# Running the first projection over half its depth while two modulation parts still load, in a hybrid diffusion block on one Trainium2 core

## The chip, the cores and the metric

The kernel is one program on one core of a Trainium2 chip. The metric is device time in microseconds; the kernel before takes 964.35 us (median of 3 runs, 964.07 to 964.42).

## The reference, cut to what matters

One layer over 384 tokens (128 context tokens, 256 latent tokens) of width 1024. The start of the layer is what this case is about:

```python
mod = (silu(cond) @ w_ada + b_ada)                 # 1024 -> 6 * 1024, for two conditionings
sh1, sc1, g1, sh2, sc2, g2 = split(mod, 6)
h = rmsnorm(x, g_norm1) * (1 + sc1) + sh1          # every feature has its own scale and shift
u = h @ w_in                                       # 1024 -> 7 * 1024
b_c, c_c, v_c, x_r, g_r, m_a, m_b = split(u)
y_a = (b_c * conv(c_c * v_c)) @ w_conv_out
x_c = conv4(x_r) + rnn_conv_b                      # four taps along the tokens
r, i = sigmoid(heads(x_c) @ w_gate_a + b), sigmoid(heads(x_c) @ w_gate_x + b)   # both directions
a = exp(-8 r softplus(-lam)); h_f, h_b = scans(a, sqrt(1 - a^2) * i * x_c)
y_b = ((h_f + h_b) * gelu(g_r)) @ w_rnn_out
x = x + g1 * ((sigmoid(m_a) * y_a + sigmoid(m_b) * y_b) @ w_o)
x = x + g2 * moe(rmsnorm(x, g_norm2) * (1 + sc2) + sh2)    # 32 experts, top 2 of one group
```

## The kernel before, in words

**Tiling.** Features lie on the partitions, in 8 blocks of 128 (`KD = 8`); the 384 tokens are the columns. Weights come in chunks of 512 output columns over the full depth of 1024, 2 MB each, into a ring of 4 slots (`ring`, `SLOTS = 4`). One list, `chunks`, is the order in which SyncE issues them (line 562); a chunk waits until the one 4 places ahead of it has been used (`wait_chunk_used`). A second list, `stream`, is the order of all PSUM tiles: tile n lies in bank n modulo 8, and may be opened only when tile n - 8 has been read (`open_tile`).

**Split products.** Each projection is computed in three passes of a rounded format: a weight quarter (128 output columns by full depth, `QUART` = 1024 numbers in each partition) is split into a high part, which ScalarE rounds (line 1255, `feed`), and a low part, which is the difference (line 475, `write_lo`). The pairs lie in `subs`, which has room for 3 quarters (`SUBS = 3`). The activations `h_hl` are split in the same way, one block k at a time: VectorE scales and shifts a block (line 1692), ScalarE rounds it (line 1309), VectorE subtracts (line 1685, `split_lo`, semaphore `h_ready`). A tile is then 24 matmuls, low weight by high h, high by low, and high by high (lines 884 to 886).

**The start.** The modulation is 12 chunks of `w_ada`. Parts 0 and 1 are the shifts `sh1` of blocks 0 to 3 and 4 to 7, parts 2 and 3 the scales `sc1` of the same blocks. Each part has a product in rows (`ada_rows`, line 820), a copy by ScalarE (line 1268), and a product that turns rows into columns (`ada_columns`, line 830). The normalised rows of x are transposed into 8 tiles (`xT`, line 809). Chunks come in the order part 0, 1, 2, 3, then `("xr", 0)`. VectorE waits for all four parts before it scales the first block. TensorE then runs `first_project`: the high parts of three quarters for each k as it comes (lines 864 and 865), their low parts (line 869), and then the fourth quarter by `project`. Between these TensorE runs matmuls on constants (line 904), whose result nobody reads. The low parts of the first three quarters are written by VectorE (`first_lo`), all later ones by GpSimd (`lo_p`).

**After it.** `W_IN` is TensorE's order: chunk `("xr", 0)`, the gate products of heads 0 and 1 (item `0`, line 896), chunk `("xr", 1)`, chunks `("c", 0)` and `("v", 0)`, the gates of heads 2 and 3 (item `1`), and so on. ScalarE and VectorE have orders of their own, written by hand: ScalarE copies xr tile h out of its bank (`copy_xr`, lines 1320 and 1321; there are two buffers, so tile h waits for the convolution of tile h - 2) and then feeds the quarter three places ahead; `gate_sigmoids` (line 1333), `gate_exps` (lines 1349 and 1354) and `gate_roots` (line 1359) follow at set places. VectorE does `conv_rnn(h)` (lines 1705 and 1709), `decay_rates` (lines 1721 to 1735), `gate_inputs` (lines 1745 to 1748), `scans` (lines 1754 to 1771) and `conv_grid` (lines 1782 to 1792). Before, `gate_inputs(0)` stands between convolutions 3 and 4; the roots of batch 0 stand between copies 5 and 6 on ScalarE. `conv_grid(0)` reads the four v tiles, and the gates of heads 2 and 3 need the banks of these tiles.

After the mixer come the router and 32 experts, whose weights go through the same ring and four more slots.

Of the kernel before, what the change touches and what calls it, by code (L numbers as in the profile page):

```python
# [34 lines left out]
P = 128  # L35
# [5 lines left out]
def layer_program(nc, x_prompt, x_sample, state_rnn, c, c_ctx, w_ada, b_ada, g_norm1, g_norm2, w_in,  # L41
# [71 lines left out]
    def add_gates(b):  # L113
        for h in (2 * b, 2 * b + 1):
            for d in range(2):
# [11 lines left out]
    START = [("par", 0), ("par", 1), ("adaR", 0), ("xT", 0), ("xT", 1), ("xT", 2), ("xT", 3), ("adaR", 1),  # L127
             ("adaC", 0), ("xT", 4), ("xT", 5), ("xT", 6), ("xT", 7), ("adaR", 2), ("adaC", 1),
             ("adaC", 2), ("adaR", 3), ("adaC", 3)]
    stream += START  # L130
    chunks += [("ada", j) for j in range(4)]
    ADA_AFTER = {("v", 0): 4, ("b", 0): 5, ("g", 0): 6, ("c", 1): 7, ("v", 1): 8, ("b", 1): 9, ("g", 1): 10,
                 ("ma", 0): 11}
    for item in W_IN:
        if isinstance(item, int):
            add_gates(item)
        else:
            add_chunk(*item)
# [24 lines left out]
    with ExitStack() as ctx:  # L163
# [158 lines left out]
        first_lo = sem("first_lo_by_vector")  # L322
# [130 lines left out]

        def wait_sub_free(eng, q):

            if q >= SUBS:
                wait_quarter_used(eng, q - SUBS)
# [6 lines left out]
        def wait_split(eng, q):  # L464

            if q < SUBS:
                eng.wait_ge(first_lo, q + 1)
            else:
                eng.wait_ge(lo_p, q - SUBS + 1)

        def write_lo(eng, q, done):

            src, pair = quarter(q)
            eng.wait_ge(hi_ready, q + 1)
            eng.tensor_tensor(pair[:, 1], src, pair[:, 0].bitcast(F32), ALU.subtract).then_inc(done, 1)  # L475
# [4 lines left out]
        def wait_chunk_used(eng, n):  # L480
# [3 lines left out]
            elif n < NSPLIT:  # L484
                if SPLIT.index(n) == 0:
                    wait_split(eng, SUBS - 1)
# [168 lines left out]
        def _(eng):  # L655
# [30 lines left out]
            for q in range(SUBS, NQ):  # L686
                write_lo(eng, q, lo_p)
# [103 lines left out]
        def _(eng):  # L791
# [63 lines left out]
            def first_project(kind, x):  # L855

                tiles = [open_tile((kind, m)) for m in range(SUBS)]
                pairs = [quarter(quarter_of(kind, m))[1] for m in range(SUBS)]
                for k in range(KD):
                    eng.wait_ge(h_ready, k + 1)  # L860
                    for m in range(SUBS):
                        if k == 0:
                            eng.wait_ge(hi_ready, m + 1)
                        eng.matmul(tiles[m][:, 0:T], pairs[m][:, 0, k, :], x[:, 1, k, :], start=(k == 0), stop=False)
                        eng.matmul(tiles[m][:, 0:T], pairs[m][:, 0, k, :], x[:, 0, k, :], start=False, stop=False)
                for m in range(SUBS):
                    wait_split(eng, m)
                    for k in range(KD):
                        mm = eng.matmul(tiles[m][:, 0:T], pairs[m][:, 1, k, :], x[:, 0, k, :],
                                        start=False, stop=(k == KD - 1))  # L870
                    mm.then_inc(tile_done, 1)
                project(kind, 0, x, range(SUBS, CT))
# [33 lines left out]
            spare = N_OF[("adaR", 2)] % BANKS  # L906
            assert spare == N_OF[("xr", SUBS)] % BANKS
            for name, number in START:
                if (name, number) == ("adaC", 3):
                    constants(spare, 1)  # L910
                start_work[name](number)
                if (name, number) == ("adaC", 2):
                    constants(spare, 1)
            constants(spare, 4)
            for n, item in enumerate(W_IN):
# [4 lines left out]
                else:  # L920
                    if n == 0:
                        first_project(item[0], h_hl)
# [308 lines left out]
        def _(eng):  # L1231
# [13 lines left out]
            fed = [0]  # L1245
# [48 lines left out]
            eng.wait_ge(mean_ready, 1)  # L1294
            eng.activation(stat[:, 0, 2, :], stat[:, 0, 1, :], ACT.Sqrt).then_inc(rms_ready, 1)
# [5 lines left out]
            for name, number in START[2:]:  # L1301
                if name == "xT":
                    ps, free = tile(("xT", number))
                    eng.activation(xTr[:, number, :], ps[:, 0:T], ACT.Copy).then_inc(free, 1)
                elif name == "adaR":
                    ada_copy(number)
            for k in range(KD):
                eng.wait_ge(h_whole, k + 1)
                eng.activation(h_hl[:, 0, k, :], xTr[:, k, :], ACT.Copy).then_inc(act_hi, 1)
                if 1 <= k <= SUBS:  # L1310
                    feed(k - 1)
# [49 lines left out]
            def copy_c(half):  # L1361
                for m in range(CT):
# [244 lines left out]
        def _(eng):  # L1607
# [27 lines left out]

            eng.wait_ge(ssq_ready, TT)
# [3 lines left out]
            for t in range(TT):  # L1640
                eng.tensor_scalar(xs[:, t, :], x_in_rows[:, t, :], stat[:, 0, 0, t:t + 1], None, ALU.mult)\
                    .then_inc(xs_ready, 1)
                if t == 1:
                    copy_params()
# [29 lines left out]
            for j in range(4):  # L1674
                ada_columns(j)
            for j in range(4):
                wait_read(eng, ("adaC", j))
            for cnd in range(2):
                last = eng.scalar_tensor_tensor(out=A1[:, :, cnd], in0=mod[:, KD:2 * KD, cnd], scalar=1.0,
# [568 lines left out]
```

## Time and profile before

| what | value |
|---|---|
| median of 3 runs | 964.35 us |
| the profiled execution's own time | 964.56 us |
| span of its trace | 962.6 us |
| TensorE busy | 887.6 us (92%) |
| VectorE busy | 595.6 us (62%) |
| GpSimd busy | 301.0 us (31%) |
| ScalarE busy | 283.4 us (29%) |

The span runs from the first to the last instruction; the profiled execution's own time is 1.96 us more. PE is TensorE, DVE VectorE, ACT ScalarE, POOL GpSimd, SP SyncE. PE is busy more than 85% of most stretches, so a gain or a loss at the start is carried on only if nothing later swallows it. Times below are counted from the first instruction.

### The profile page before, as it was taken

The numbers are of one execution on the slowest core, as the hardware profiler recorded it, in microseconds if no ns is written. First come the engines' busy times: TensorE is split into PE (matmuls) and PEld (weight loads), VectorE is DVE, ScalarE is ACT, GpSimd is POOL, SyncE is SP. The second block draws the span as 40 slices with busy tenths as digits, with TensorE's granted clock in tenths as the row PEclk, the third lists the DMA queues.
The fourth block names the chain that finished last, engine by engine and source line by source line (L and its number), as shares of the span: only waits on it lengthen the run. The fifth ranks groups of instructions, "written<-read, shape, count | busy, mean of one in ns | idle before, by whom it ended". The sixth has DMA issues, their size and how long they took to land.

```text
span 962.6 us, 12626 instructions
## 1 busy us (share of the span) xinstructions
PE 887.6 (92%) x4502; PEld 551.5 (57%) x4502; DVE 595.6 (62%) x987; ACT 283.4 (29%) x499; POOL 301.0 (31%) x232
## 2 busy tenths in 40 slices
PE   3998999999999999999899999998989889989895
PEld 1688987888899999855334443433433333433331
DVE  2589976596502542235367777775767657767677
ACT  4474373736233432011212121211111111212122
POOL 0046626354455545122213313321222221313100
PEclk9999999999999999999999999999999999999998
DMA  9962545463654348535789999999999999999992
GB/s 344 356 243 92 180 173 177 173 233 125 221 210 174 119 136 294 196 155 218 311 326 411 416 416 413 419 422 393 415 390 417 392 402 390 411 396 406 401 422 82
DMA packets 61866, 285.70 MB, mean 297 GB/s; under 512 B 6879, under 2 KB 11263, under 8 KB 47476
## 3 DMA queue, kind: packets, MB, share of 16 engines
q1 hardware_dynamic: 58212, 278.63, 74.8%
q0 software_dynamic: 2480, 3.11, 1.1%
q10 hardware_dynamic: 1120, 3.24, 0.9%
q8 instruction: 34, 0.56, 0.2%
q14 instruction: 20, 0.16, 0.0%
HBM read 286.80 MB, written 3.19 MB: 301 GB/s over the span
## 4 chain that ended last, share of the span: by engine, by line
PE 57%; DMA 25%; DVE 10%; ACT 3%; issue 2%; SPq 1%; POOL 0%; DVEq 0%; ACTq 0%
DMA ring<-in_w 16%; PE bank L1106 9%; PE bank L884 8%; PE bank L885 8%; PE bank L886 8%; PE bank L1121 7%; PE bank L952 4%; DMA slot<-in_w 4%; DMA gate_w<-in_w 3%; PE bank L1107 2%; PE bank L1083 2%; PE bank L820 2%; DVE xcy L1709 1%; DMA cp<-modulation_rows 1%; PE bank L1061 1%
## 5 line engine op out<-in xcount | busy, mean ns | idle before, releaser
L475 POOL TENSOR_TENSOR subs<-ring,subs 128x1024 fp32r<-128x1024 f32 x69 | 175.8, 2555 | 213.8 <-ACT subs L1255 213.8
L884 PE MATMUL bank<-h_hl,subs 128*128 128x384 f32 x488 | 166.5, 341 | 7.1 <-POOL subs L475 4.1
L885 PE MATMUL bank<-h_hl,subs 128*128 128x384 f32 x488 | 164.2, 337 | 0.0
L886 PE MATMUL bank<-h_hl,subs 128*128 128x384 f32 x488 | 164.2, 336 | 0.0
L2050 DVE TENSOR_TENSOR lru<-bank,cp 128x512 f32<-128x512 f32 x186 | 116.2, 677 | 58.6 <-PE bank L1083 58.6
L1106 PE MATMUL bank<-ring,x_T 128*64 128x512 f32 x256 | 116.7, 596 | 10.0 <-DMA ring<-in_w 4.2
L1107 PE MATMUL bank<-ring,x_T 128*64 128x512 f32 x256 | 118.6, 604 | 0.0
L2059 DVE TENSOR_TENSOR hg<-hg,lru 128x512 f32<-128x512 f32 x186 | 116.6, 679 | 0.0
L671 POOL COPY idx<-lists 64x1 uint32 (+1 forms) x31 | 5.5, 179 | 304.8 <-PE bank L1061 300.2
L1106 PE MATMUL bank<-slot,x_T 128*64 128x512 f32 x192 | 89.3, 606 | 11.3 <-DMA slot<-in_w 6.3
L884 PEld LDWEIGHTS bank<-h_hl,subs 128*128 128x128 f32 x488 | 91.7, 188 | 13.6 <-issue 9.6
L1255 ACT ACTIVATE subs<-ring 128x1024 fp32r<-128x1024 f32 x72 | 76.1, 1060 | 68.9 <-PE bank L886 68.9
L1547 ACT ACTIVATE lru<-bank 64x512 f32<-64x512 f32 x32 | 19.0, 594 | 248.7 <-PE bank L1107 248.7
L885 PEld LDWEIGHTS bank<-h_hl,subs 128*128 128x128 f32 x488 | 91.8, 188 | 0.5
L886 PEld LDWEIGHTS bank<-h_hl,subs 128*128 128x128 f32 x488 | 91.7, 188 | 0.0
L1107 PE MATMUL bank<-slot,x_T 128*64 128x512 f32 x192 | 89.6, 608 | 0.0
L2077 DVE SCALAR_TENSOR_TENSOR xcy<-bank,weight_col,lru 64x256 f32<-64x256 f32 x64 | 37.3, 662 | 68.2 <-ACT lru L1547 64.6
L1106 PEld LDWEIGHTS bank<-ring,x_T 128*64 128x64 f32 x256 | 32.7, 136 | 69.1 <-issue 65.7
L684 POOL COPY weight_col<-slot_weight 64x1 f32 (+1 forms) x32 | 67.7, 2118 | 3.2 <-DVE slot_weight L2106 3.2
L1540 ACT ACTIVATE y_hl<-bank 64x512 fp32r<-64x512 f32 x62 | 36.7, 592 | 106.9 <-PE bank L1123 106.2
L1083 PE MATMUL bank<-y_hl,token_oh 128*128 128x512 f32 x186 | 59.5, 428 | 0.0
L1106 PEld LDWEIGHTS bank<-slot,x_T 128*64 128x64 f32 x192 | 24.8, 138 | 58.7 <-issue 57.0
(248 smaller groups left out, 1516.9 us busy)
## 6 DMA issues: line engine op xcount, KB each, us to landing
ring<-in_w SPq DMA_DIRECT2D x40, 2048.0 KB, 28.0
slot<-in_w SPq DMA_DIRECT2D x30, 2048.0 KB, 28.5
ring<-in_w_in SPq DMA_DIRECT2D x14, 2048.0 KB, 8.1
ring<-in_w_ada SPq DMA_DIRECT2D x12, 2048.0 KB, 8.8
gate_w<-in_w SPq DMA_DIRECT2D x10, 2048.0 KB, 29.0
ring<-in_w SPq DMA_DIRECT2D x16, 1024.0 KB, 30.7
slot<-in_w SPq DMA_DIRECT2D x12, 1024.0 KB, 31.5
ring<-in_w_rnn_out SPq DMA_DIRECT2D x2, 2048.0 KB, 8.4
```

The source lines that it names most:

```text
L475: eng.tensor_tensor(pair[:, 1], src, pair[:, 0].bitcast(F32), ALU.subtract).then_inc(done, 1)
L684: eng.tensor_copy(weight_col[:, s:s + 1], slot_weight[:, bass.ds(e, 1)]).then_inc(weight_cols, 1)
L884: eng.matmul(ps[:, 0:T], pair[:, 1, k, :], x[:, 0, k, :], start=(k == 0), stop=False)
L885: eng.matmul(ps[:, 0:T], pair[:, 0, k, :], x[:, 1, k, :], start=False, stop=False)
L886: mm = eng.matmul(ps[:, 0:T], pair[:, 0, k, :], x[:, 0, k, :], start=False, stop=(k == KD - 1))
L1083: eng.matmul(bank[SPREAD[b % 3]][:, :], token_oh[s % 2][:, t * P:(t + 1) * P], y_hl[:, half, :], start=True, stop=True).then_inc(spread_do ...
L1106: eng.matmul(ps[HALF:P, :], x_T[:, k, :], w1_k[:, k, :], start=(k == 0), stop=(k == KD - 1))
L1107: mm = eng.matmul(ps[0:HALF, :], x_T[:, k, :], w3_k[:, k, :], start=(k == 0), stop=(k == KD - 1))
L1121: eng.matmul(ps[0:HALF, :], zT_buf[:, j * HALF:(j + 1) * HALF], w[:, j, 0:CW], start=(j == 0), stop=(j == JF - 1))
L1255: eng.activation(pair[:, 0], src, ACT.Copy).then_inc(hi_ready, 1)
L2050: eng.tensor_tensor(y_gated[:, b % 3, :], bank[SPREAD[b % 3]][:, :], G2[:, 0 if t == 0 else 1, half * CW:(half + 1) * CW], ALU.mult).then_ ...
L2059: eng.tensor_tensor(rows, rows, y_gated[:, b % 3, :], ALU.add).then_inc(added, 1)
```

## The change

Six edits, all in the first eighth of the span:

1. The chunks come as part 0, part 2, `("xr", 0)`, part 1, part 3. With parts 0 and 2 blocks 0 to 3 of h can be scaled; blocks 4 to 7 need parts 1 and 3.
2. `first_project` works on all four tiles of the chunk, over depth 0 to 3 first and depth 4 to 7 after; between its matmuls stand the row and column products of parts 1 and 3. `subs` is cut into six halves of quarters for it; the seventh and eighth reuse the first two, after `half_used`.
3. All low parts are GpSimd's: eight halves for the first chunk (`write_half_lo`), then quarters 4 and on.
4. `("xr", 1)` comes ahead of the gate products of heads 0 and 1.
5. ScalarE copies all xr tiles before `gate_sigmoids(0)`, and three c tiles before `gate_roots(0)`; VectorE does all eight convolutions before `gate_inputs(0)`.
6. The parameters are copied, and the silu taken, before the root of the first norm. Of the matmuls on constants two are left.

```diff
-    W_IN = [("xr", 0), 0, ("xr", 1), ("c", 0), ("v", 0), 1, ("b", 0), ("g", 0), 2, ("c", 1), ("v", 1), 3,
+    W_IN = [("xr", 0), ("xr", 1), 0, ("c", 0), ("v", 0), 1, ("b", 0), ("g", 0), 2, ("c", 1), ("v", 1), 3,
...
-    stream += START
-    chunks += [("ada", j) for j in range(4)]
+    START = [("par", 0), ("par", 1), ("adaR", 0), ("adaR", 2), ("xT", 0), ("xT", 1), ("xT", 2), ("xT", 3),
+             ("adaC", 0), ("adaC", 2), ("xT", 4), ("xT", 5), ("xT", 6), ("xT", 7)]
+    stream += START + [("adaR", 1), ("adaC", 1), ("adaR", 3), ("adaC", 3)]
+    chunks += [("ada", 0), ("ada", 2), ("xr", 0), ("ada", 1), ("ada", 3)]
...
+        def half_quarter(r):
+            m, k0 = r % CT, (KD // 2) * (r // CT)
+            part = r % (2 * SUBS)
+            cols = slice((part % 2) * (QUART // 2), (part % 2 + 1) * (QUART // 2))
+            return slot_k(C_OF[("xr", 0)])[:, k0:k0 + KD // 2, m * P:(m + 1) * P], \
+                subs[:, part // 2, :, cols].rearrange("p x (k n) -> p x k n", k=KD // 2)
...
+        def write_half_lo(eng, r):
+            src, pair = half_quarter(r)
+            eng.wait_ge(hi_ready, r + 1)
+            eng.tensor_tensor(pair[:, 1], src, pair[:, 0].bitcast(F32), ALU.subtract).then_inc(lo_p, 1)
...
-            for q in range(SUBS, NQ):
-                write_lo(eng, q, lo_p)
+            for r in range(2 * CT):
+                write_half_lo(eng, r)
+            for q in range(CT, NQ):
+                write_lo(eng, q)
...
+            def first_project(x):
+                K2 = KD // 2
+                def high_parts(k):
+                    eng.wait_ge(h_ready, k + 1)
+                    for m in range(CT):
+                        r = CT * (k // K2) + m
+                        if k == 0:
+                            open_tile(("xr", m))
+                        if k % K2 == 0:
+                            eng.wait_ge(hi_ready, r + 1)
+                        ps, pair = bank[N_OF[("xr", m)] % BANKS], half_quarter(r)[1]
+                        eng.matmul(ps[:, 0:T], pair[:, 0, k % K2, :], x[:, 1, k, :], start=(k == 0), stop=False)
+                        eng.matmul(ps[:, 0:T], pair[:, 0, k % K2, :], x[:, 0, k, :], start=False, stop=False)
+                def low_parts(r):
+                    ps, pair = bank[N_OF[("xr", r % CT)] % BANKS], half_quarter(r)[1]
+                    eng.wait_ge(lo_p, r + 1)
+                    for j in range(K2):
+                        k = K2 * (r // CT) + j
+                        mm = eng.matmul(ps[:, 0:T], pair[:, 1, j, :], x[:, 0, k, :], start=False, stop=(k == KD - 1))
+                    return mm
+                for k in range(K2):
+                    if k == K2 - 1:
+                        ada_rows(1)
+                    high_parts(k)
+                low_parts(0)
+                ada_columns(1)
+                low_parts(1)
+                ada_rows(3)
+                low_parts(2)
+                low_parts(3).then_inc(half_used, 1)
+                ada_columns(3)
+                for k in range(K2, KD):
+                    high_parts(k)
+                for m in range(CT):
+                    low_parts(CT + m).then_inc(tile_done, 1)
...
+            ada_copy(0)
+            ada_copy(2)
+            for k in range(4):
+                copy_xT(k)
+            half_hi(0)
+            copy_xT(4)
+            h_hi(0)
+            half_hi(1)
+            copy_xT(5)
+            half_hi(2)
+            copy_xT(6)
+            h_hi(1)
+            half_hi(3)
+            copy_xT(7)
+            h_hi(2)
+            half_hi(4)
+            h_hi(3)
+            half_hi(5)
+            ada_copy(1)
+            ada_copy(3)
+            half_hi(6)
+            half_hi(7)
+            h_hi(4)
+            h_hi(5)
+            feed(CT)
+            h_hi(6)
+            h_hi(7)
...
-            copy_xr(2)
-            copy_xr(3)
+            for h in range(2, KD):
+                copy_xr(h)
             gate_sigmoids(0)
             gate_exps(0)
-            copy_xr(4)
-            copy_xr(5)
+            copy_c(0, range(0, 3))
             gate_roots(0)
-            copy_xr(6)
-            copy_xr(7)
-            copy_c(0)
+            copy_c(0, range(3, CT))
...
-            for q in range(SUBS):
-                write_lo(eng, q, first_lo)
...
-            conv_rnn(2)
-            conv_rnn(3)
+            for h in range(2, KD):
+                conv_rnn(h)
             gate_inputs(0)
-            for h in range(4, KD):
-                conv_rnn(h)
             scans(0)
```

On VectorE the loop over the blocks of h is now in two halves, each behind its own two parts of the modulation.

## Rows read from the trace of the kernel before

**Rows 1.** Chain that ended last, 112 to 130 us: start, us, what.

```profile
124.67 0.34 DVE cp L1783
...
125.06 1.57 PE bank L896 x4
```

**Rows 2.** The same chain, 150 to 160 us.

```profile
155.40 0.42 DVE xcy L1806
```

**Rows 3.** Stretch 50.5 to 125 us: PE, PEld, DVE, ACT, POOL busy (instructions), clock, DMA.

```profile
50.50:125.00 74.50, 68.58 (x369) 61.22 (x367) 72.60 (x82) 41.34 (x69) 42.80 (x16) 1.00 0.51 176
```

**Rows 4.** Chunk issues by SyncE from 4.9 to 6 us, and their landing.

```profile
L562 SPq DMA_DIRECT2D ring<-in_w_ada x2: 582/2656/4731, 4.9 to 5.5; - x2
DMA to landing us min/median/max: 14.3/16.7/19.1
```

**Rows 5.** The first issue of a chunk, from 4 to 4.9 us.

```profile
L562 SPq DMA_DIRECT2D ring<-in_w_ada x1: 425/425/425, 4.5 to 4.5; - x1
DMA to landing us min/median/max: 9.3/9.3/9.3
```

**Rows 6.** TensorE in order of time: start, us, line, shapes [idle before].

```profile
16.09 3.64 PE L820 MATMUL bank<-ring,cvec 128*32 128x512 f32 x16 [6.54 <-ACT cvec L1299]
...
21.87 1.92 PE L820 MATMUL bank<-ring,cvec 128*32 128x512 f32 x16
...
33.30 1.02 PE L830 MATMUL bank<-selc,xcy 128*128 128x2 f32 x8
...
54.03 0.41 PE L884 MATMUL bank<-h_hl,subs 128*128 128x384 f32 x1 [1.43 <-POOL subs L475]
...
58.27 4.06 PE L896 MATMUL bank<-xcy,gate_w 128*128 128x387 f32 x12
```

**Rows 7.** VectorE in order of time.

```profile
35.01 1.25 DVE L1692 TENSOR_SCALAR hg<-hg,A,mod 128x128 f32<-128x128 f32 x4
36.34 0.56 DVE L1685 TENSOR_TENSOR h_hl<-hg,h_hl 128x384 fp32r<-128x384 f32 x1
...
44.33 3.49 DVE L475 TENSOR_TENSOR subs<-ring,subs 128x1024 fp32r<-128x1024 f32 x3
50.51 0.48 DVE L1705 TENSOR_SCALAR xcy<-xrp,pT 128x387 f32<-128x387 f32 x1 [2.69 <-ACT xrp L1321]
51.03 5.95 DVE L1709 SCALAR_TENSOR_TENSOR xcy<-xrp,pT,xcy 128x387 f32<-128x387 f32 x3
56.91 0.47 DVE L1705 TENSOR_SCALAR xcy<-xrp,pT 128x387 f32<-128x387 f32 x1
57.41 1.94 DVE L1709 SCALAR_TENSOR_TENSOR xcy<-xrp,pT,xcy 128x387 f32<-128x387 f32 x3
59.27 2.33 DVE L1721 TENSOR_SCALAR sp<-sp 128x16 f32<-128x16 f32 x1
...
66.64 0.48 DVE L1705 TENSOR_SCALAR xcy<-xrp,pT 128x387 f32<-128x387 f32 x1
```

**Rows 8.** GpSimd in order of time, 50 to 62 us.

```profile
51.51 5.06 POOL L475 TENSOR_TENSOR subs<-ring,subs 128x1024 fp32r<-128x1024 f32 x2 [49.05 <-ACT subs L1255]
58.84 5.04 POOL L475 TENSOR_TENSOR subs<-ring,subs 128x1024 fp32r<-128x1024 f32 x2 [2.28 <-ACT subs L1255]
```

**Rows 9.** GpSimd by form: one product over 512 columns.

```profile
L703 POOL TENSOR_TENSOR cp<-hg,mod_sb 128x512 f32<-128x512 f32 x6 | 7.6, 1269 | 42.8 <-DVE hg L1897 35.0 <-DVE xcy L1916 7.8
```

**Rows 10.** ScalarE in order of time, gates of heads 0 and 1, and copy 7.

```profile
60.96 1.28 ACT L1333 ACT_TABLE_LOAD   x1
...
66.83 1.28 ACT L1349 ACT_TABLE_LOAD   x1 [0.66 <-DVE rate L1735]
...
70.17 2.13 ACT L1354 ACTIVATE lru<-lru,rate 128x387 f32<-128x387 f32 x4
...
87.76 0.28 ACT L1320 ACTIVATE xrp<-bank 128x128 f32<-128x128 f32 x1 [2.95 <-DVE xcy L1709]
```

**Rows 11.** VectorE at batch 1: idle before the product that needs the roots.

```profile
140.08 1.77 DVE L1754 TENSOR_TENSOR lru<-lru 128x1548 f32<-128x1548 f32 x1 [1.56 <-ACT lru L1359]
```

More of the change, by code:

```diff
@@ L137, in layer_program @@
         else:
-            add_chunk(*item)
+            if item == ("xr", 0):
+                stream += [("xr", m) for m in range(CT)]
+            else:
+                add_chunk(*item)
             if item in ADA_AFTER:
@@ L862, in first_project @@
                         if k == 0:
[L863 to L871, printed above, removed]
@@ L1243, in tile @@
                 return bank[n % BANKS], bank_free[n % BANKS]
-            fed = [0]
+            fed = [CT]
             def feed(last_q):
@@ L1359, in gate_roots, with copy_c @@
                 eng.activation(r_f, r_f, ACT.Sqrt).then_inc(root_done, 1)
-            def copy_c(half):
-                for m in range(CT):
+            def copy_c(half, ms=range(CT)):
+                for m in ms:
                     ps, free = tile(("c", CT * half + m))
@@ L1672, in norm2_gain @@
                         .then_inc(gain_ready, 1)
[L1674 to L1679, printed above, removed]
-                                                in1=pT[:, GN1:GN1 + KD], op0=ALU.add, op1=ALU.mult)
-            then(last)
             def split_lo(x_hl, x, k, count, done):
@@ L1686, in split_lo @@
                     .then_inc(done, 1)
-            for k in range(KD + 1):
-                if k < KD:
-                    wait_read(eng, ("xT", k))
-                    for cnd, (a, b) in enumerate(((0, NP_TOK), (NP_TOK, T))):
-                        last = eng.tensor_scalar(xTr[:, k, a:b], xTr[:, k, a:b], A1[:, k, cnd:cnd + 1],
-                                                 mod[:, k, cnd:cnd + 1], ALU.mult, ALU.add)
-                    last.then_inc(h_whole, 1)
-                if k:
-                    eng.wait_ge(h_whole, k)
-                    split_lo(h_hl, xTr, k - 1, k, h_ready)
-            for q in range(SUBS):
-                write_lo(eng, q, first_lo)
+            for half in range(2):
+                ks = range(CT * half, CT * (half + 1))
+                for j in (half, 2 + half):
+                    ada_columns(j)
+                for j in (half, 2 + half):
+                    wait_read(eng, ("adaC", j))
+                for cnd in range(2):
+                    last = eng.scalar_tensor_tensor(out=A1[:, ks.start:ks.stop, cnd],
+                                                    in0=mod[:, KD + ks.start:KD + ks.stop, cnd], scalar=1.0,
+                                                    in1=pT[:, GN1 + ks.start:GN1 + ks.stop],
+                                                    op0=ALU.add, op1=ALU.mult)
+                then(last)
+                for k in range(ks.start, ks.stop + 1):
+                    if k < ks.stop:
+                        wait_read(eng, ("xT", k))
+                        for cnd, (a, b) in enumerate(((0, NP_TOK), (NP_TOK, T))):
+                            last = eng.tensor_scalar(xTr[:, k, a:b], xTr[:, k, a:b], A1[:, k, cnd:cnd + 1],
+                                                     mod[:, k, cnd:cnd + 1], ALU.mult, ALU.add)
+                        last.then_inc(h_whole, 1)
+                    if k > ks.start:
+                        eng.wait_ge(h_whole, k)
+                        split_lo(h_hl, xTr, k - 1, k, h_ready)
             def conv_rnn(h):
```

67 lines of the change are left out of this document (26 added, 41 removed).

## The prediction

> **What bounds the kernel now.** I read the chain that ended last first, then the stretches, then the queues of the engines in order of time. TensorE holds most of the chain, but at the start it is led by others. At 124.67 us the chain is VectorE's read of the last v tile, and TensorE resumes behind it at 125.06 with the gates of heads 2 and 3 [rows 1]; the next time it changes to VectorE is 155.40, in work that those same gates released [rows 2]. So whatever this change does, it counts by how far it moves that read, which ends at 125.0. What is behind it moves with it: gates, scans, the gates after them, ring slots, and so the expert weights. I carry the shift to the end at one to one.
>
> From 50.5 to 125.0 VectorE is busy 72.60 of 74.5 us, and GpSimd writes 16 low parts in that time, mean 2.7 [rows 3]. The two hinder each other. A convolution alone has 0.47 us and three operations in 1.94, and the next thing starts 2.36 after it (56.91 to 59.27). The one at 50.51 ran beside two low parts, and its three operations took 5.95 [rows 7, 8]: 4.0 longer, 2.0 for each low part. The even tiny operation at 59.27 took 2.33. So each low part costs VectorE 2.0 us when VectorE has work, and its own work in this stretch is 74.5 - 16 x 2.0 = 42.5 us.
>
> **Parameters first.** ScalarE's silu no longer waits for the root. It can be ready near 12.4, but the first chunk lands at 4.46 + 9.3 = 13.8 [rows 5], so the first rows start at 13.8 and not at 16.09. They took 3.64 there against 1.92 for the same 16 matmuls later [rows 6], and I take 3.64 again: 17.4. The normalised x comes about 1 us later and is not needed until 21. Bound: 0 to 2.3 gained on this step; it is swallowed by the next landing.
>
> **Order of the chunks.** Landings are 13.8, 4.9 + 14.3 = 19.2, 5.5 + 19.1 = 24.6 [rows 4, 5], and then 5.4 apart: 30.0 and 35.5. Part 2 is now second. TensorE: rows of part 2, 19.2 to 21.1; four transposes, 1.4; two column products of 1.0 [rows 6]: 24.4. Before, the last column product ended at 33.30 + 1.02 = 34.3 and scaling began 0.7 behind it, at 35.01 [rows 6, 7]. So scaling of block 0 begins at 25.1, 9.9 us earlier. The deferred chunks (the second xr, the gate weights) land as before; chunk c waits now for the eighth low half, some 4 us later than it was issued, and has 20 us to spare: 0.
>
> **First half of the depth.** The work: 4 blocks x 8 matmuls and 16 low matmuls, at 4.2 / 24 = 0.174 each (54.03 to 58.27 [rows 6]), is 8.3 us; the rows and columns of parts 1 and 3, 2 x (1.9 + 1.0) = 5.8. Block 0 goes tile by tile behind ScalarE, which now places six high halves and the last four copies of x between the blocks: it ends near 30.7 and not at 28. Against VectorE stand six low halves of 1.27 each (the nearest size that GpSimd shows [rows 9]). Each stops one operation of the scaling or the split, some 1.0 each. Walking the four engines in turn, h blocks come at 27.9, 31.9, 33.8 and 34.4, and TensorE is without a gap only from 33.8. It then needs 11.2 more (two blocks, parts 1 and 3, 16 low matmuls): the columns of part 3 end at 45.0. Without any hindrance it would be 42.9; that is the lower bound, 47 the upper.
>
> **Second half.** Before, 2.6 us passed from the columns (34.3) to the first split block (36.34 + 0.56 = 36.9) [rows 7]. Now the seventh and eighth low halves stand on GpSimd just then, and cost 1.5: 49.2. Then four blocks and the low parts, 8.3, and 1.4 of waiting for block 6, because the whole quarter 4 is fed and subtracted beside the splits: 59.0. All of the chunk ends at 58.27 in the kernel before [rows 6]; TensorE has gained nothing there, and the four tiles come out together: the first at 57.0, and ScalarE's copy of it ends at 57.6. Before, VectorE could begin with its first convolution at 50.51 [rows 7]. So VectorE starts 7.1 later (1.8 later without hindrance). The 3.49 us of low parts that VectorE loses stood in a wait that was still 2.69 long behind them [rows 7]: worth 0.
>
> **From there to the last v read.** VectorE's own work is the same 42.5. The low parts beside it are those of quarters 5 to 18, 14 of them (quarters 3 and 4 are now earlier); one lies in the wait for the roots, so 13 x 2.0 = 26.0.
>
> New idle time comes from edits 4 and 5. The last gate tile needs the bank of xr tile 7, and copy 7 needs convolution 5. That ends at 57.6 + 6 x 2.36 + 3.4 for the decay rates (66.64 - 59.27 less two hindrances of 2.0 [rows 7]) + 5 x 2.0 = 85.2; copy 7 at 85.8, against 88.3 before [rows 10]. But all gate functions stand behind it now: a feed of 1.0 and then 10.7 us of tables, sigmoids, exponentials and tanh (60.96 to 72.30 less a wait of 0.66 [rows 10]), which end at 97.5. VectorE has done convolutions 6 and 7 and the first products by 93.9 and idles 3.6. Before, convolutions 4 to 7 filled this. The roots follow `gate_inputs` at once, and VectorE idles 1.6 for them, as at batch 1 [rows 11]. TensorE's c tiles also wait for these sigmoids (until about 89), but with v they are done at 123, so they don't set the end.
>
> The sum: 57.6 + 42.5 + 26.0 + 3.6 + 1.6 = 131.3, against 125.0: 6.3 us later. The profiled execution took 964.56 (span 962.6 and 1.96 around it), 0.2 over the median of 964.35. 964.56 + 6.3 = 970.9, and beside the median 970.7.
>
> **The rivals.** *B, the low halves don't hinder.* They are short, ScalarE spaces them out, and VectorE may get in first. Then the first tile is 5.3 earlier, the sum 126.0, and the time 965.4. For it: which of the two begins first is a matter of some hundredths here. Against it: at 59.27 an operation over 16 columns was caught too [rows 7]. The Trainium skill (SBUF — State Buffer, "🔬 SBUF: two separate sides") says of the ports that VectorE and GpSimd share that whichever starts first has them for the whole instruction and the other fully blocks. The trace agrees (5.95 against 1.94); no row shows VectorE against half-size parts, where the rule gives the same as my walk, or B if VectorE starts first.
>
> *C, faster.* Without hindrance TensorE would end the first chunk at 42.9 + 2.6 + 8.3 = 53.8, 4.5 before 58.27, and the gates that now follow the second chunk no longer stop it. If VectorE reaches the last v read before 120.5 this gain goes through: 964.56 - 4.5 - 0.2 = 959.9. For it: TensorE is busy 68.58 of 74.5 us there [rows 3], so work that reaches it early is soon used. Against it: VectorE was without idle time from 50.5 on, and nothing is taken from its work but two hindrances. It decides if VectorE's chain is shorter than I count by 11 us.
>
> *D, a clock loss on top.* TensorE is nearly idle from 25.8 to 33.8, with two constants left of six. The granted clock is 1.00 (the 2.4 GHz level) throughout 50.5 to 125 [rows 3], yet the first rows took 1.7 us more than later ones [rows 6]. Twice that, on the 11.2 us without a gap, is 3.4: 974.1. The skill (TensorE: Matmul & The Clock Gate, "🔬 Part 1: The HAM clock gate") says that activity releases the lower clock and idleness brings it back; no row here shows that in the middle of the kernel.
>
> *E, no effect*: early gains and the later idle time cancel, 964.4.
>
> **Chances.** The forecast 0.56; B 0.13; C 0.17; D 0.08; E 0.06. What a measurement tells from no change is about 0.2%, 1.9 us. Faster is C, 0.17; within 0.2% B (it is +1.1) and E, 0.19; slower 0.64. The likeliest case has its own range, 967.5 to 974 (the columns of part 3 at 42.9 to 47, one or two hindrances more or less). The range for 8 in 10 leaves out C and a tail above: 963.5 to 974.8.
>
> **What would show it.** Right: the first low half beside a scaling operation of over 1 us; first matmul near 28; columns of part 3 near 45; first convolution near 57.6; an idle stretch of VectorE before its `gate_inputs(0)`; the last v read near 131; the later stages as long as before. Wrong: splits and scalings of 0.4 to 0.6 us beside low halves (B), or VectorE's convolutions starting by 52 and its chain reaching the v read before 120 (C). If the shift at the v read is not found at the end, the step of carrying it was wrong.

## The result and the profile after the change

The changed kernel takes 973.49 us (median of 4, 971.44 to 976.64) against 964.29 on the same chip: ratio 1.010, interval 1.008 to 1.012. Timed again beside later experiments it took 976.51 against 964.41, ratio 1.012 (1.008 to 1.016). It is slower, by 9.2 and by 12.1 us; a loss of 6.3 was forecast. The profiled execution took 971.44 (span 969.7), the lowest of the four.

The chain of waits after the change, 134 to 140 us (start, us, what), answers to [rows 1]:

```profile
134.87 0.28 DVE cp L1849
135.16 0.34 DVE cp L1850
135.50 0.04 issue
135.54 1.57 PE bank L934 x4
```

The last v read ends at 135.50 and releases the gates at 135.54, where before it was 125.06. The shift there is 10.5 us, which covers the 9.2 of the medians. How it came about is in two stretches of VectorE and in TensorE's clock. First the scaling and the splits, with GpSimd's rows of the same time in the second fence (start, us, line, operation, shapes, count, [idle before]); [rows 7] answer to them:

```profile
25.05 0.24 DVE L1752 SCALAR_TENSOR_TENSOR A<-mod,pT 128x4 f32<-128x4 f32 x2
25.32 2.29 DVE L1761 TENSOR_SCALAR hg<-hg,A,mod 128x128 f32<-128x128 f32 x4
27.68 0.56 DVE L1742 TENSOR_TENSOR h_hl<-hg,h_hl 128x384 fp32r<-128x384 f32 x1
28.16 2.68 DVE L1761 TENSOR_SCALAR hg<-hg,A,mod 128x128 f32<-128x128 f32 x2
30.76 1.63 DVE L1742 TENSOR_TENSOR h_hl<-hg,h_hl 128x384 fp32r<-128x384 f32 x1
...
46.44 0.94 DVE L1752 SCALAR_TENSOR_TENSOR A<-mod,pT 128x4 f32<-128x4 f32 x2
...
51.10 2.75 DVE L1761 TENSOR_SCALAR hg<-hg,A,mod 128x128 f32<-128x128 f32 x2
...
59.94 0.48 DVE L1772 TENSOR_SCALAR xcy<-xrp,pT 128x387 f32<-128x387 f32 x1 [4.45 <-ACT xrp L1390]
```

```profile
25.61 1.26 POOL L490 TENSOR_TENSOR subs<-ring,subs 128x512 fp32r<-128x512 f32 x1 [23.17 <-ACT subs L1347]
28.18 5.35 POOL L490 TENSOR_TENSOR subs<-ring,subs 128x512 fp32r<-128x512 f32 x4 [1.30 <-ACT subs L1347]
...
51.08 2.37 POOL L484 TENSOR_TENSOR subs<-ring,subs 128x1024 fp32r<-128x1024 f32 x1 [2.56 <-ACT subs L1289]
```

Two scalings that take 0.67 alone took 2.68 at 28.16, beside the first two of the four low halves that GpSimd wrote from 28.18: 1.0 for each half. Even two operations over 4 columns took 0.94 at 46.44 instead of 0.24. The two scalings at 51.10, 20 ns behind the start of a whole low part, took 2.75. The first convolution comes at 59.94, before at 50.51.

Then the gates. VectorE, 95 to 112 us, which [rows 11] answer to:

```profile
95.05 1.84 DVE L1812 TENSOR_TENSOR lru<-lru,xcy 128x774 f32<-128x774 f32 x2 [0.24 <-ACT lru L1402]
100.51 1.77 DVE L1814 TENSOR_TENSOR lru<-lru 128x1548 f32<-128x1548 f32 x1 [3.62 <-ACT lru L1423]
102.32 3.85 DVE L1815 SCALAR_TENSOR_TENSOR lru<-lru 128x1548 f32<-128x1548 f32 x1
108.70 3.71 DVE L1821 TENSOR_TENSOR lru<-lru 128x1548 f32<-128x1548 f32 x1 [2.53 <-ACT lru L1428]
```

It idles 3.62 for the exponentials and 2.53 for the roots; in the kernel before, convolutions stood in both places. The product at 108.70, which takes 1.77 alone, took 3.71 beside a low part.

Last, TensorE's clock. Stretches of the changed kernel (us, length, PE busy, granted clock, DMA share, GB/s), then the same of the kernel before; [rows 6] are of this time:

```profile
28.00:32.00 4.00, 3.28 (x8) 0.57 1.05 386
48.00:56.00 8.00, 5.81 (x19) 0.57 0.82 280
80.00:84.00 4.00, 4.00 (x17) 0.63 0.96 348
```

```profile
28.00:32.00 4.00, 4.00 (x35) 1.00 1.05 387
48.00:56.00 8.00, 6.57 (x38) 1.00 1.05 389
80.00:84.00 4.00, 4.00 (x25) 1.00 1.05 403
```

For much of three stretches TensorE ran at its lower level, 1.2 GHz; before, it ran at 2.4 GHz in all of them. Each time it had been waiting just ahead (2.27 us for the first split block, 4.12 for the fifth, 3.33 for a low part). Rows of the changed TensorE, around block 4:

```profile
45.12 0.95 PE L845 MATMUL bank<-selc,xcy 128*128 128x2 f32 x8
50.19 0.69 PE L884 MATMUL bank<-h_hl,subs 128*128 128x384 f32 x1 [4.12 <-DVE h_hl L1742]
50.67 0.52 PE L885 MATMUL bank<-h_hl,subs 128*128 128x384 f32 x1
50.99 0.52 PE L884 MATMUL bank<-h_hl,subs 128*128 128x384 f32 x1
...
58.38 2.99 PE L893 MATMUL bank<-h_hl,subs 128*128 128x384 f32 x16
```

Products start 0.32 apart there and not 0.174.

### The profile page after: what moved, and what is told of

Read it like the earlier page. It is cut to its first block, busy times and chain, and to the rows that moved or that the text cites. A ratio compares the mean times of both kernels' runs of the same rounds, so it can differ in the third digit from the quotient of the medians.

```text
span 969.7 us, 12623 instructions
## 1 busy us (share of the span) xinstructions
PE 890.4 (92%) x4494; PEld 555.8 (57%) x4494; DVE 594.6 (61%) x986; ACT 283.8 (29%) x503; POOL 302.6 (31%) x239
## 4 chain that ended last, share of the span: by engine, by line
PE 56%; DMA 26%; DVE 11%; ACT 3%; issue 2%; SPq 2%; POOL 0%; DVEq 0%; ACTq 0%
DMA ring<-in_w 13%; DMA slot<-in_w 10%; PE bank L1140 9%; PE bank L922 8%; PE bank L923 8%; PE bank L924 8%; PE bank L1155 7%; PE bank L986 4%; PE bank L1141 3%; PE bank L1117 2%; PE bank L835 2%; DMA cp<-modulation_rows 1%; DMA ring<-in_w_ada 1%; PE bank L1095 1%; SPq L646 1%
## 5 line engine op out<-in xcount | busy, mean ns | idle before, releaser
L484 POOL TENSOR_TENSOR subs<-ring,subs 128x1024 fp32r<-128x1024 f32 x68 | 173.0, 2551 | 181.1 <-ACT subs L1289 181.1
L922 PE MATMUL bank<-h_hl,subs 128*128 128x384 f32 x480 | 164.3, 342 | 9.2 <-POOL subs L484 4.7
L923 PE MATMUL bank<-h_hl,subs 128*128 128x384 f32 x480 | 162.3, 338 | 0.0
L924 PE MATMUL bank<-h_hl,subs 128*128 128x384 f32 x480 | 162.2, 338 | 0.0
L922 PEld LDWEIGHTS bank<-h_hl,subs 128*128 128x128 f32 x480 | 90.7, 189 | 16.2 <-issue 10.2
L1289 ACT ACTIVATE subs<-ring 128x1024 fp32r<-128x1024 f32 x68 | 71.8, 1059 | 70.5 <-PE bank L924 70.5
L923 PEld LDWEIGHTS bank<-h_hl,subs 128*128 128x128 f32 x480 | 90.7, 189 | 0.4
L924 PEld LDWEIGHTS bank<-h_hl,subs 128*128 128x128 f32 x480 | 90.8, 189 | 0.0
L697 POOL COPY weight_col<-slot_weight 64x1 f32 (+1 forms) x32 | 61.9, 1937 | 3.2 <-DVE slot_weight L2171 3.2
```

The source lines that it names most:

```text
L697: eng.tensor_copy(weight_col[:, s:s + 1], slot_weight[:, bass.ds(e, 1)]).then_inc(weight_cols, 1)
L922: eng.matmul(ps[:, 0:T], pair[:, 1, k, :], x[:, 0, k, :], start=(k == 0), stop=False)
L923: eng.matmul(ps[:, 0:T], pair[:, 0, k, :], x[:, 1, k, :], start=False, stop=False)
L924: mm = eng.matmul(ps[:, 0:T], pair[:, 0, k, :], x[:, 0, k, :], start=False, stop=(k == KD - 1))
L1289: eng.activation(pair[:, 0], src, ACT.Copy).then_inc(hi_ready, 1)
```

## The experiments

The theory T is the forecast's: low halves by GpSimd stop VectorE, the first tile is late, and the new order of gates adds idle time; its rivals are that one of these is harmless, that the clock is what costs (D), and that the shift is not carried to the end. All runs were timed against the kernel before on their chip: 964.22 for the first four, 964.41 for the next four, 965.31 for the last three. Two markers from each profile tell most: where the first convolution starts, and where the last v read of the first half ends (50.51 and 125.01 in the kernel before, so 74.50 between them; 59.94 and 135.50 after, 75.56).

**The old order of gates, in the changed kernel.**

```diff
-W_IN = [("xr", 0), ("xr", 1), 0, ("c", 0), ...
+W_IN = [("xr", 0), 0, ("xr", 1), ("c", 0), ...
 # ScalarE: gate_sigmoids(0), gate_exps(0) after copy_xr(3), gate_roots(0) after copy_xr(5)
 # VectorE: gate_inputs(0) after conv_rnn(3), conv_rnn(4..7) behind it
```

> The changed kernel with its edits 4 and 5 undone: ScalarE's gate functions go back between the copies of xr, VectorE takes gate_inputs(0) after convolution 3 and the gates follow the first xr chunk; the half-depth start and the low parts by GpSimd stay. Theory (the forecast's sum): the two idle stretches of VectorE before its second L1814 product (3.6 us) and before L1821 (2.5) disappear or shrink to under 1.5 together; the first convolution still comes near 60, and the last v read comes near 130 to 131 instead of 135.5; time 4 to 5 us below the changed kernel, about 968. Rival (the order is harmless, the whole loss is the late first tile): idle time moves elsewhere, v read and time as in the changed kernel, 972 to 973.

Measured: 969.65, ratio 1.0048 (1.003 to 1.0067). First convolution 61.55, last v read 132.83: 71.28 between them instead of 75.56. VectorE, 78 to 109 us:

```profile
78.51 1.83 DVE L1815 TENSOR_TENSOR lru<-lru,xcy 128x774 f32<-128x774 f32 x2
80.92 1.77 DVE L1817 TENSOR_TENSOR lru<-lru 128x1548 f32<-128x1548 f32 x1 [0.58 <-ACT lru L1423]
...
108.47 1.76 DVE L1824 TENSOR_TENSOR lru<-lru 128x1548 f32<-128x1548 f32 x1
```

The idle 3.62 is 0.58, the 2.53 is gone. T holds: between the two markers the order costs 4.3 us. The v read was 2 us later than expected, mostly because this execution began its convolutions 1.6 later (its granted clock was 0.65 from 28 to 36, against 0.79 in the first profile), and the time is 1.7 above the 968 expected.

**The new order alone, in the kernel before.**

```diff
-W_IN = [("xr", 0), 0, ("xr", 1), ...
+W_IN = [("xr", 0), ("xr", 1), 0, ...
 # and ScalarE's and VectorE's order of the changed kernel; its start stays as before
```

> The kernel before with edits 4 and 5 alone: all copies of xr and all eight convolutions ahead of gate functions and gate_inputs(0), gates after the second xr chunk. Nothing of the start changes, VectorE's first convolution stays at 50.5. Theory: the idle stretches appear here too (3.6 and 1.6 to 2.5 us) and the last v read moves from 125.0 to 130 to 131: time 969 to 971. Rival (the order is harmless when the first tile is early): v read within 1 us of 125, time 964 to 965.

Measured: 972.06, ratio 1.0061 (1.0039 to 1.0084). VectorE, 96 to 108 us:

```profile
96.24 1.77 DVE L1744 TENSOR_TENSOR lru<-lru 128x1548 f32<-128x1548 f32 x1 [3.62 <-ACT lru L1354]
...
104.43 3.72 DVE L1751 TENSOR_TENSOR lru<-lru 128x1548 f32<-128x1548 f32 x1 [2.53 <-ACT lru L1359]
```

The same 3.62 and 2.53 appear with the old start. The last v read is at 131.32, 79.55 behind the first convolution at 51.77, so 5.05 longer than before. The rival is out: between the markers the order costs 4.3 to 5.1 wherever the first tile is. Undone it takes the two idle stretches away, alone it brings them. The first convolution did not stay at 50.5: it came 1.26 later, at a granted clock of 0.79 from 28 to 36, and the time is 7.8 above the kernel before, 1 to 3 more than expected; the v read alone gives 6.3 of that.

**TensorE kept busy in its waits, in the changed kernel.**

```diff
+wait_read(eng, ("xT", 3)); constants(spare, 3)      # ahead of block 0
 for k in range(K2):
     high_parts(k)
+    if k == 0: constants(spare, 1)
...
+wait_read(eng, ("adaC", 1)); constants(spare, 5)    # ahead of block 4
+constants(N_OF[("xr", KD - 1)] % BANKS, 4)          # ahead of the last xr tile
```

> The changed kernel with 13 extra products of constants put on TensorE in its waits (3 before the first block, 1 after it, 5 before block 4, 4 before the last xr tile), into banks that are free then; nothing else differs. Theory of the clock: the granted clock, which fell to 0.5 to 0.7 at 28 to 32, 48 to 56 and 80 to 84 us, stays above 0.9 there; the first chunk ends near 59.5 instead of 61.38, gates(0) take under 4 us instead of 5.37, the last v read comes 2 to 3 us earlier, the time is near 970.5, and the runs lie closer together than 971.4 to 976.6. Rival: the clock in these stretches is not what costs; v read within 0.5 us, time 972 to 973 with the same spread.

Measured: 971.24, ratio 1.0065 (1.004 to 1.009); seven runs, 969.25 to 972.82. First convolution 58.68, last v read 134.49. Stretches of TensorE:

```profile
28.00:32.00 4.00, 2.84 (x10) 1.00 1.05 387
48.00:56.00 8.00, 6.03 (x30) 1.00 0.81 291
80.00:84.00 4.00, 4.00 (x19) 1.00 1.04 400
85.00:100.00 15.00, 12.07 (x47) 0.77 0.00 1
```

The three stretches run at the upper level now, and the first chunk ends at 60.07 instead of 61.38. But the clock falls in a new place, 85 to 100, VectorE idles 5.20 for the roots instead of 2.53, and the v read gains 1.0 and not 2 to 3. The idle 3.62 before the exponentials is unchanged, so the clock at 80 to 84 did not cause it. By the medians this kernel is 2.3 and 5.3 us below the two timings of the changed one (973.49 and 976.51), but the interval of its ratio overlaps that of the first (1.008 to 1.012), so what the clock costs at the end is not settled; in the profiles it is 1.3 at the end of the first chunk. It is not the main cost: with these three places mended 7.0 of the loss are still there.

**The low halves by VectorE, in the changed kernel.**

```diff
 # VectorE, behind the splits of each half
+for r in (range(0, 6) if half == 0 else range(6, 8)):
+    write_half_lo(eng, r)
 # GpSimd
-for r in range(2 * CT): write_half_lo(eng, r)
```

> The changed kernel with its eight low halves subtracted by VectorE itself (six after the splits of blocks 0 to 3, two after those of blocks 4 to 7) and none by GpSimd, which begins with quarter 4. Theory (the low halves beside VectorE cost it about 1 us each): the scaling operations and splits of blocks 0 to 3 take 0.2 to 0.6 us throughout, blocks are ready at about 26.5, 29, 30.5 and 31.5 instead of 28.2, 32.4, 34.4 and 35.2; part 3 ends at 43 to 45 on TensorE instead of 46.07, the first convolution comes 1 to 3 us earlier than 59.94, time 970 to 972. Rival B (they do not hinder): blocks come as in the changed kernel, and the low halves on VectorE only lengthen it, so the first convolution is 1 to 2 us later and the time 973 to 975.

Measured: 969.36, ratio 1.0054 (1.0036 to 1.0072). VectorE:

```profile
25.00 1.25 DVE L1763 TENSOR_SCALAR hg<-hg,A,mod 128x128 f32<-128x128 f32 x4
26.34 0.56 DVE L1744 TENSOR_TENSOR h_hl<-hg,h_hl 128x384 fp32r<-128x384 f32 x1
26.81 0.67 DVE L1763 TENSOR_SCALAR hg<-hg,A,mod 128x128 f32<-128x128 f32 x2
28.54 0.56 DVE L1744 TENSOR_TENSOR h_hl<-hg,h_hl 128x384 fp32r<-128x384 f32 x1 [1.07 <-ACT h_hl L1354]
...
31.27 3.70 DVE L494 TENSOR_TENSOR subs<-ring,subs 128x512 fp32r<-128x512 f32 x6
...
46.24 2.78 DVE L1763 TENSOR_SCALAR hg<-hg,A,mod 128x128 f32<-128x128 f32 x2
...
54.06 0.48 DVE L1776 TENSOR_SCALAR xcy<-xrp,pT 128x387 f32<-128x387 f32 x1 [2.61 <-ACT xrp L1392]
```

Four scalings take 1.25 and not 2.29, two 0.67 and not 2.68. The blocks are ready at 26.89, 29.10, 30.41 and 31.35, within 0.4 of what T said. The first convolution comes 5.9 us earlier, more than the 1 to 3 expected, and so does the v read (129.64); the median is 4.1 below the changed kernel's first timing. Part of the 5.9 is the clock, which was 1.00 at 28 to 36 here and 0.96 at 48 to 56 (though 0.66 at 44 to 48). Rival B is out. What remains hindered is the pair at 46.24, beside the first whole low part.

**One part alone: the first three low parts by GpSimd, in the kernel before.**

```diff
 # GpSimd
-for q in range(SUBS, NQ): write_lo(eng, q, lo_p)
+for q in range(NQ): write_lo(eng, q, first_lo if q < SUBS else lo_p)
 # VectorE
-for q in range(SUBS): write_lo(eng, q, first_lo)
```

> The kernel before with one part of the change alone: the first three low parts (whole quarters, 1.22 us each on VectorE at 44.33 to 47.82) are written by GpSimd as soon as their high parts are there, which is at 37.8, 39.1 and 40.5, beside the scaling and the splits. Theory (each low part costs VectorE about 2.0 us while it has work): blocks 2 to 7 come up to 5 us later, the last split ends near 49 to 50 instead of 44.41, the 3.49 us that VectorE saves lay in a wait and give nothing, the first convolution comes near 53 to 56 instead of 50.51 and the time is 967 to 969. Rival (low parts by GpSimd cost nothing there): last split near 44.5, first convolution at 50.5 or up to 0.5 earlier, time 964 to 965.

Measured: 970.61, ratio 1.0047 (1.0021 to 1.0074). VectorE, then GpSimd:

```profile
36.41 0.66 DVE L1692 TENSOR_SCALAR hg<-hg,A,mod 128x128 f32<-128x128 f32 x2
...
37.46 4.80 DVE L1692 TENSOR_SCALAR hg<-hg,A,mod 128x128 f32<-128x128 f32 x2
...
43.70 2.71 DVE L1692 TENSOR_SCALAR hg<-hg,A,mod 128x128 f32<-128x128 f32 x2
...
55.30 0.48 DVE L1704 TENSOR_SCALAR xcy<-xrp,pT 128x387 f32<-128x387 f32 x1 [5.57 <-ACT xrp L1321]
```

```profile
37.45 4.67 POOL L475 TENSOR_TENSOR subs<-ring,subs 128x1024 fp32r<-128x1024 f32 x2 [34.99 <-ACT subs L1255]
43.85 2.42 POOL L475 TENSOR_TENSOR subs<-ring,subs 128x1024 fp32r<-128x1024 f32 x1 [1.73 <-ACT subs L1255]
```

This is the cleanest measure of the hindrance, taken on VectorE's own rows. Two scalings beside two low parts took 4.80 instead of 0.66, two beside one 2.71: 4.14 + 2.05 = 6.19 for three, 2.06 each. The first convolution is at 55.30 (+4.8), the last v read at 129.79 (+4.8), the time +5.3 at the medians, 1.6 above the upper end expected. TensorE, waiting for blocks, had a granted clock of 0.54 and 0.61 from 40 to 48; that could add to the later tiles, but the last split, which doesn't wait for TensorE, came 5.3 later too (49.73 against 44.41). VectorE saved three operations of 1.22 (at 44.33 in [rows 7]), and they gave nothing, as they had stood in a wait. (The Trainium skill, SBUF — State Buffer, "Who interferes with whom", says that whoever starts first has the shared port pair for the whole instruction. The trace agrees: each scaling caught, though it needs 0.34 to 0.41 alone, ended 0.09 to 0.16 us behind GpSimd's operation.)

**What is left of the change: the half depth and the parameters.**

```diff
 # the changed kernel, with both edits from above: old order of gates,
 # and the eight low halves by VectorE
```

> The changed kernel with the order of gates and copies of before and the low halves subtracted by VectorE, without any added products of constants: the half-depth start and the parameters first are all that is left of the change. From the runs so far: first convolution 54 to 56, 71.3 us from it to the last v read, which is at 125.5 to 127.5; time 964 to 966. If the added constants in the run with them (963.43) were what made up for the late first convolution, the granted clock shows stretches near 0.5 to 0.7 between 28 and 60 us here and the time is 965 to 967; if they did nothing, 963 to 964.

Measured: 963.75 against 965.31, ratio 0.9975 (0.9948 to 1.0003). First convolution 54.94, last v read 126.22. The granted clock was 1.00 at 28 to 36 us and 0.79 at 44 to 52. So what is left is no slower than the kernel before and shows no gain that the measurement can tell. TensorE does finish the chunk earlier (56.34, before 58.27), but the first tile is 4.4 later, and VectorE's chain makes up only 3.2 of that.

**The same with constants in the waits.**

```diff
 # as the kernel above, and constants ahead of blocks 0, 1 and 4 (3 + 1 + 5)
```

> The changed kernel with only its half-depth start left: the order of gates and copies of before, the eight low halves subtracted by VectorE (none by GpSimd), and 9 products of constants in TensorE's waits ahead of blocks 0, 1 and 4. By the steps measured one at a time: first convolution at 53 to 54 (54.06 with the low halves by VectorE, up to 1 less for the clock), and from it to the last v read 71.3 us (as with the old order): 124.5 to 125.5, so time within 1 us of the kernel before, about 964. Rival (the half-depth start gives TensorE room that counts): v read at 121 or earlier, time 960 or less. Rival (the two undone parts overlap): v read 127 or later, time 966 or more.

Measured: 963.43 against 964.41, ratio 0.9978 (0.9952 to 1.0004); granted clock 1.00 from 24 to 125. First convolution 55.38, last v read 126.65. It gives what the kernel without constants gives: 0.79 or 1.00 at 44 to 52 made no difference that the measurement can tell. The time is as expected, but both markers came later than expected (53 to 54 and 124.5 to 125.5). The ten runs lie within 962.02 to 965.42, those without constants within 958.99 to 966.48.

**The parameters first, alone, in the kernel before.**

```diff
 # ScalarE: the silu ahead of the root
-eng.wait_ge(mean_ready, 1)
-eng.activation(stat[:, 0, 2, :], ..., ACT.Sqrt)
 ... ACT.Silu ...
+eng.wait_ge(mean_ready, 1)
+eng.activation(stat[:, 0, 2, :], ..., ACT.Sqrt)
 # VectorE: copy_params() ahead of mean_square(0)
```

> The kernel before with one part of the change alone: the silu of the conditioning and the copies of the parameters ahead of the root. Theory (swallowed by the landing of the next chunk): the first modulation rows start at 13.8 to 14.2 instead of 16.09, the second ones at 19.2 as before or a little earlier, the last split within 0.3 us of 44.41, the time within 1 us of the kernel before. Rival (TensorE, without a gap at 24 to 36 us in the kernel before, passes the gain on): the last split 1 to 2 us earlier and the time 1 to 2 us less.

Measured: 967.24 against 965.31, ratio 1.0016 (0.9981 to 1.0051): unclear, and no gain. The rows start at 14.26 instead of 16.09, but the next chunks still land when they did. TensorE waits for them, and in the profiled run the clock fell. TensorE, 28 to 36 us:

```profile
28.77 0.89 PE L904 MATMUL bank<-iota,ones 128*128 128x384 f32 x2
30.53 3.58 PE L820 MATMUL bank<-ring,cvec 128*32 128x512 f32 x16 [0.87 <-DMA ring<-in_w_ada]
```

The same 16 products take 1.92 at full clock ([rows 6]). The last split ended 1.6 later, at 46.04, which fits neither expectation. That the earlier start caused this is not shown: the run with only the new order of gates, whose start is that of the kernel before, showed a clock of 0.77 at 28 to 32 too.

**The changed kernel again.**

> The changed kernel itself, unaltered, beside the others on one chip. Theory (the late v read is carried to the end one to one, and the low 971.44 of the profiled execution was a lucky phase of the transfers near the first expert): last v read between 134.5 and 135.6 again, median 972.5 to 974.5. Rival (half of the shift is given back behind the wo stage as a rule): median 969.5 to 971.5.

Measured: 976.51 (four runs, 976.06 to 977.10). Its profile has the first convolution at 61.60 and the last v read at 137.16, so again 75.56 between them; the start took 1.7 longer, with a granted clock of 0.63 from 28 to 36 and 0.72 from 48 to 60. Of the two expectations neither number held, but the theory behind the first did: v read + 12.1, time + 12.1.

**A load moved, to find the late part.** Behind the output projection (the wo stage), VectorE in the kernel before waits 3.67 us for a DMA before it writes the first expert's gated product (the first z):

```profile
474.46 1.14 DVE L2077 SCALAR_TENSOR_TENSOR xcy<-bank,weight_col,lru 64x256 f32<-64x256 f32 x2 [3.67 <-DMA cp<-modulation_rows]
```

```diff
-            load(2, 2, 1)
             load_mod(3, G2)
+            load(2, 2, 1)
```

> The kernel before with one line moved: the 1 MB load of the modulation rows for the second gain (11.5 us from issue to landing, and the last release of the first z at 474.46) is issued ahead of a 2 MB expert weight load instead of behind it. Theory (the first expert's chain sets the end from there): the rows land 4 to 5 us earlier, the first z starts at 470.8, where its other input is ready, and the time falls by 2.5 to 4 us to about 961. Rival (from there on the transfers of the expert weights set the end, at a DMA share of 0.97): the first z is earlier but the time is within 1 us of the kernel before.

Measured: 963.42 against 964.41, ratio 0.9997 (0.9977 to 1.0017). VectorE in that run:

```profile
471.06 1.14 DVE L2077 SCALAR_TENSOR_TENSOR xcy<-bank,weight_col,lru 64x256 f32<-64x256 f32 x2 [0.37 <-POOL weight_col L684]
```

The first z came 3.4 earlier, and the profiled run took 959.83, but the ten runs lie between 959.83 and 967.24 and the median moved 1.0. By the medians the rival holds, and most of the 3.4 doesn't reach the end. What speaks for the transfers as the cause is the DMA share, 0.97 from 520 to 960 us in the kernel before and 0.96 here; but it was not tested, and where the gain goes in a run that loses it was not profiled.

**Both together.**

```diff
 # the kernel with half depth, old order, low halves by VectorE and constants, and
-            load(2, 2, 1)
             load_mod(3, G2)
+            load(2, 2, 1)
```

> The kernel of the run before this one with the load of the second gain's modulation rows also issued ahead of the 2 MB expert load. If both gains are real and add up: about 961, below both kernels. If the expert transfers set the end: as the run without the moved load.

Measured: 962.27 against 964.41, ratio 0.9975 (0.996 to 0.9989), the runs 961.23 to 964.14. It is faster than the kernel before by 0.25%. Which part gives it is not told apart: the half depth with constants and the moved load each have an interval that reaches 1 by themselves. First convolution 55.26, last v read 126.56.

## Why the prediction came out as it did

The direction and the mechanism were right; the size was too small. 973.49 lies within the likeliest case's 967.5 to 974, the second timing, 976.51, above it and above the wider range too. The shift at the last v read was forecast as 6.3 and is 10.5 in the profile; of the missing 4.2, 2.3 are ahead of the first convolution (59.94, where 57.6 was forecast) and 1.9 behind it (75.56 for 73.7). That the first median is only 2.8 above the 970.7 is partly luck, as less arrived at its end than at its v read. Rival C needed a v read before 120.5; even without low halves and with the old order it came at 126.22. The terms:

- **Start and columns.** First rows forecast 13.8, measured 14.18; part 2 at 19.2 and 19.60; scaling at 25.1 and 25.32. Right; the sum written out gives 25.2.
- **Low halves beside the scaling.** Blocks forecast at 27.9, 31.9, 33.8, 34.4; measured 28.24, 32.39, 34.41, 35.16. The mechanism is shown by the run without them. Columns of part 3 ended at 46.07, forecast 45.0: 1.1 more. In the run without the low halves VectorE read them at 42.78, which fits the bound of 42.9.
- **From the columns to the first tile.** Block 4 forecast 4.2 behind the columns, measured 4.1. But then 9.8 us to the end of the chunk were forecast and 11.2 passed, as 16 of its products ran at the lower clock. The end is at 61.38, forecast 59.0. With constants it was 60.07, so the clock is 1.3 of the 2.4, the largest single term that the sum lacked: its cost was kept apart as rival D at 8 in 100, though it came with waits that the forecast itself counted. That D's 974.1 lies near 973.49 is luck. Its 3.4 was taken from the first rows, which took 3.64 for 1.92, and the profile gives the granted clock as 1.00 there (16 to 20 us in the kernel before). Sixteen such products took nearly the same 3.58 where the profile does show a lower clock (at 30.53 in the run with the parameters first), so why the first ones are slow stays open.
- **Low parts in the long stretch.** Two fewer were forecast, at 2.0 each, and a third hidden in the wait for the roots. 14 ran there, as forecast. The old order with half depth shows 71.28 against 74.50, 3.2 less, with 0.58 of new idle time in it, so the two were worth 3.8. Right. The 2.0 itself was 2.06 where it could be measured by itself.
- **New idle time.** 3.6 forecast and 3.62 measured before `L1814`; 1.6 forecast and 2.53 measured before `L1821`, since ScalarE does three copies of c and their feeds ahead of the roots; another 0.24 before the first products, for the sigmoids, was not forecast. That is 1.2 of the 1.9 that were missing in this stretch. The forecast's 5.2 of idle time less the low part hidden in it is 3.2 for the order as a whole, and it cost 4.3 to 5.1.
- **Carried to the end.** From the v read to the first product of the wo stage it is 276.2 us in both profiles (401.18 and 411.75 less the reads), so up to there one to one was right. At the end it holds roughly: the medians give 9.2 and 12.1, the v reads 10.5 and 12.1. The first profiled run is only 6.9 above the profile of before: 3.5 were given back behind the wo stage. 2.0 of that are in the first z, which waited 1.70 for the same DMA and not 3.67:

```profile
483.07 1.14 DVE L2142 SCALAR_TENSOR_TENSOR xcy<-bank,weight_col,lru 64x256 f32<-64x256 f32 x2 [1.70 <-DMA cp<-modulation_rows]
```

- **Parameters first**: taken as 0, and no gain was found.

The shift of the first profile splits at the v read like this: half depth on the first convolution + 3.6 (54.06 less 50.51), low halves with their clock + 5.9, two low parts fewer - 3.2, order of gates + 4.3: 10.6, measured 10.5. That it adds up shows nothing by itself, as each term is the difference of two neighbouring profiles; what the runs show is where it lies. The first figure is 4.4 in the other run without low halves, so one execution can differ by 1 us in each.

What stays open: several kernels with the half depth lie 2.4 to 2.8 us lower in time than their v reads say (126.22, 1.2 later, and a median 1.6 below the kernel before; 132.83, 7.8 later, and 5.4 above; with constants 134.49, 9.5 later, and 7.0 above), while the new order alone lies 1.5 higher. A v read is from one execution and a median from others, and no stage was found that explains it.

## What to carry to other kernels

A subtraction handed to GpSimd is not free help while VectorE has work of its own: here each cost VectorE 2.06 us for the 1.22 that it would have taken itself. Give it away only where VectorE waits. Starting a chain of products on half its inputs earlier doesn't help when all tiles then finish together and the next engine is the one that sets the pace, since what counts then is the first tile that it can take (here 4.4 us later, though the chunk ended 1.9 earlier). And work that waits for another engine's table functions wants independent work standing beside it: moving that ahead turned 6 us of it into idle time.

## What the runs showed of the hardware beyond this

The kernel before, which had lain within 964.07 to 964.42 in its first three runs, lay between 961.04 and 969.67 in the 28 runs of one comparison, and its time goes with its mean granted clock: seven runs at 0.993 average 962.1 us, five at 0.988 average 966.9. Which of the two drives the other is not shown. So one profile is one draw, and three runs within 0.4 us say little about the spread. The changed kernel had 0.981 to 0.985 in its first four runs. Where the clock falls isn't fixed by the code: the same kernel had it at 30 us in one profile (0.57 from 28 to 32) and until 36 in another (0.63 from 28 to 36), and with TensorE kept busy at three places it fell at a fourth. (The Trainium skill, TensorE: Matmul & The Clock Gate, "🔬 Part 1: The HAM clock gate", says that idleness throttles the clock and activity releases it. The trace agrees: 0.57 in the stretches of the waits of 2.27 and 4.12 us, and 1.00 there once products of constants filled them.)
